# The last tile of the layer-1 projection normalised, rotated and split in three parts of heads

## What was changed

For the last tile (END, number 11) alone, the steps of squaring, summing, power, rotation and splitting are done in three parts: heads 0 to 7 (chunk 0), 8 to 15 (chunk 1) and the 4 heads of k (chunk 2). ACT squares the first two parts ahead of the third chunk's copy. The first transposing batch holds heads 0 to 9, so it waits for two parts; the second waits for all three. The program's other tiles keep their steps, and the loops of ACT and DVE end one or two turns earlier.

```diff
--- before.py
+++ after.py
@@ -1496,6 +1496,10 @@
             c.sem(n) for n in ("rotated", "high_ready", "parts_ready", "qkT_done", "qT_ready"))
         by_head = parts[:].rearrange("p (h s d) -> p h s d", s=2, d=DH)
         pairs = ((0, 0, AX_H), (1, AX_H, HEADS))
+        END = TILES - 1
+        thirds = ((0, 0, AX_H // 2), (0, AX_H // 2, AX_H), (1, AX_H, HEADS))
+        third_squared, third_ms, third_rms, third_rotated, third_high, third_low = (
+            c.sem(n) for n in ("third_squared", "third_ms", "third_rms", "third_rotated", "third_high", "third_low"))
 
         def heads(t):
             return qk[:, t % 2, :].rearrange("p (h d) -> p h d", d=DH)
@@ -1563,8 +1567,12 @@
                 for t in range(TILES + 1):
                     if t + 2 < TILES:
                         layer_norm_root(t + 2)
-                    if t:
+                    if 1 <= t < TILES:
                         head_norm_root(t - 1)
+                pool.wait_ge(rms_ready, END)
+                for n, (which, lo, hi) in enumerate(thirds):
+                    pool.wait_ge(third_ms, n + 1)
+                    pool.tensor_tensor(ms[:, 1, lo:hi], ms[:, 0, lo:hi], half[:, lo:hi], ALU.pow).then_inc(third_rms, 1)
 
             @block.tensor
             def _(pe):
@@ -1577,7 +1585,9 @@
                     last.then_inc(xT_done, 1)
 
                 def turn_qk(t, batch):
-                    if batch == 0:
+                    if t == END:
+                        pe.wait_ge(third_low, 2 + batch)
+                    elif batch == 0:
                         pe.wait_ge(parts_ready, t + 1)
                     if t or batch:
                         pe.wait_ge(qT_ready, 2 * t + batch)
@@ -1653,6 +1663,18 @@
                         act.wait_ge(qkT_done, 2 * t)
                     nc.scalar.activation(by_head[:, :, 0, :], heads(t), ACT.Copy).then_inc(high_ready, 1)
 
+                def square_third(n):
+                    which, lo, hi = thirds[n]
+                    act.wait_ge(copied, CHUNKS * END + n + 1)
+                    act.wait_ge(rotated, END)
+                    nc.scalar.activation(ra[:, lo:hi, :], heads(END)[:, lo:hi, :], ACT.Square).then_inc(third_squared, 1)
+
+                def high_third(n):
+                    which, lo, hi = thirds[n]
+                    act.wait_ge(third_rotated, n + 1)
+                    act.wait_ge(qkT_done, 2 * END)
+                    nc.scalar.activation(by_head[:, lo:hi, 0, :], heads(END)[:, lo:hi, :], ACT.Copy).then_inc(third_high, 1)
+
                 def copy_q(t, batch):
                     act.wait_ge(qkT_done, 2 * t + batch + 1)
                     if batch == 0:
@@ -1670,22 +1692,31 @@
                     if k >= len(soon):
                         act.wait_ge(w_in[k], 16)
                     nc.scalar.activation(wh[:, k, :], raw[k][:], ACT.Copy).then_inc(w_high, 1)
-                for t in range(TILES + 2):
-                    if t < TILES:
-                        copy_chunk(t, 0)
+                for t in range(TILES):
+                    copy_chunk(t, 0)
                     if t >= 2:
                         copy_q(t - 2, 0)
                     if t + 1 < TILES:
                         high_x(t + 1)
-                    if t < TILES:
-                        copy_chunk(t, 1)
+                    copy_chunk(t, 1)
                     if t >= 2:
                         copy_q(t - 2, 1)
-                    if 1 <= t <= TILES:
+                    if t:
                         high(t - 1)
-                    if t < TILES:
+                    if t < END:
                         copy_chunk(t, 2)
                         square(t)
+                square_third(0)
+                square_third(1)
+                copy_chunk(END, 2)
+                square_third(2)
+                copy_q(END - 1, 0)
+                copy_q(END - 1, 1)
+                high_third(0)
+                high_third(1)
+                copy_q(END, 0)
+                high_third(2)
+                copy_q(END, 1)
 
             @block.vector
             def _(v):
@@ -1715,11 +1746,14 @@
                     s.link(nc.vector.tensor_reduce(ms[:, 0, :], ra[:], AX.X, ALU.add))
                     nc.vector.tensor_scalar(ms[:, 0, :], ms[:, 0, :], 1.0 / DH, RMS_EPS, ALU.mult, ALU.add).then_inc(ms_ready, 1)
 
-                def rotate(t):
+                def tables(t):
                     v.wait_ge(rope_in[t % 2], 16 * (t // 2 + 1))
                     for n in range(2):
                         table = rope[:, t % 2, n * DH:(n + 1) * DH].rearrange("p (o d) -> p o d", o=1).to_broadcast([P, 2, DH])
                         s.add(nc.vector.tensor_tensor(turned[:, n], norm2[:, n], table, ALU.mult))
+
+                def rotate(t):
+                    tables(t)
                     of = heads(t)
                     v.wait_ge(rms_ready, t + 1)
                     s.link(nc.vector.tensor_tensor(of, of, ms[:, 1, :].rearrange("p (h o) -> p h o", o=1).to_broadcast([P, HEADS, DH]), ALU.mult))
@@ -1761,7 +1795,33 @@
                     s.add(nc.vector.tensor_copy(norm2[:, 1, :, lo:mid], norm2[:, 0, :, mid:hi]))
                     s.add(nc.vector.tensor_copy(norm2[:, 1, :, mid:hi], norm2[:, 0, :, lo:mid]))
                 s.settle()
-                for t in range(TILES + 1):
+                def mean_square_third(n):
+                    which, lo, hi = thirds[n]
+                    v.wait_ge(third_squared, n + 1)
+                    s.link(nc.vector.tensor_reduce(ms[:, 0, lo:hi], ra[:, lo:hi, :], AX.X, ALU.add))
+                    nc.vector.tensor_scalar(ms[:, 0, lo:hi], ms[:, 0, lo:hi], 1.0 / DH, RMS_EPS, ALU.mult, ALU.add).then_inc(third_ms, 1)
+
+                def rotate_third(n):
+                    which, lo, hi = thirds[n]
+                    of = heads(END)[:, lo:hi, :]
+                    v.wait_ge(third_rms, n + 1)
+                    s.link(nc.vector.tensor_tensor(of, of, ms[:, 1, lo:hi].rearrange("p (h o) -> p h o", o=1).to_broadcast([P, hi - lo, DH]), ALU.mult))
+                    s.add(nc.vector.tensor_tensor(ra[:, lo:hi, :], of, turned[:, 0, which:which + 1, :].to_broadcast([P, hi - lo, DH]), ALU.mult))
+                    for axis in range(2):
+                        lo_d = axis * DH // 2
+                        mid, hi_d = lo_d + DH // 4, lo_d + DH // 2
+                        for b, e, x, y in ((lo_d, mid, mid, hi_d), (mid, hi_d, lo_d, mid)):
+                            s.add(nc.vector.tensor_tensor(rb[:, lo:hi, b:e], of[:, :, x:y],
+                                                          turned[:, 1, which:which + 1, b:e].to_broadcast([P, hi - lo, e - b]), ALU.mult))
+                    s.settle()
+                    nc.vector.tensor_tensor(of, ra[:, lo:hi, :], rb[:, lo:hi, :], ALU.add).then_inc(third_rotated, 1)
+
+                def low_third(n):
+                    which, lo, hi = thirds[n]
+                    v.wait_ge(third_high, n + 1)
+                    nc.vector.tensor_tensor(by_head[:, lo:hi, 1, :], heads(END)[:, lo:hi, :], by_head[:, lo:hi, 0, :].bitcast(F32), ALU.subtract).then_inc(third_low, 1)
+
+                for t in range(TILES):
                     if t + 2 < TILES:
                         stats_of(t + 2)
                     if t:
@@ -1774,6 +1834,16 @@
                         low_x(t + 1)
                     if t:
                         low(t - 1)
+                mean_square_third(0)
+                mean_square_third(1)
+                tables(END)
+                rotate_third(0)
+                mean_square_third(2)
+                rotate_third(1)
+                low_third(0)
+                low_third(1)
+                rotate_third(2)
+                low_third(2)
 
 
 def axial_attention(c, m, keys, values, cat, early):
```

## The program it belongs to

```python
def rms_norm(x, g):
    xf = x.astype(jnp.float32)
    return (xf * lax.rsqrt(jnp.mean(xf * xf, -1, keepdims=True) + RMS_EPS)).astype(x.dtype) * g

def mixer_axial(x, w_in, q_norm, k_norm, w_out, ang_row, ang_col):
    B, S, _ = x.shape
    q, k, v = jnp.split(x @ w_in, [C_Q, C_Q + C_KV], axis=-1)      # 1024, 256 and 256 columns
    q = rms_norm(q.reshape(B, S, AX_HEADS, HEAD_DIM), q_norm)      # 16 heads of 64
    k = rms_norm(k.reshape(B, S, AX_KV_HEADS, HEAD_DIM), k_norm)   # 4 heads of 64
    v = v.reshape(B, S, AX_KV_HEADS, HEAD_DIM)
    hd = HEAD_DIM // 2
    q = jnp.concatenate([apply_rope(q[..., :hd], ang_row), apply_rope(q[..., hd:], ang_col)], axis=-1)
    k = jnp.concatenate([apply_rope(k[..., :hd], ang_row), apply_rope(k[..., hd:], ang_col)], axis=-1)
    return blocked_attention(q, k, v) @ w_out
```

## Baseline

| | |
|---|---|
| time, median of 3 runs | 3666.42 us (3663.82 to 3667.58) |
| the profiled execution: its own time | 3664.1 us |
| the profiled execution: span | 3662.2 us |
| busy: PE, DVE, ACT, POOL | 91%, 70%, 55%, 11% |
| mean granted TensorE clock | 0.954 of full speed |
| last tile: last multiplication starts | 1899.62 us |
| last tile: its store of q is issued | 1924.24 us |
| next stage: its first load is issued | 1929.13 us |

### Profiler output for the unedited kernel

The page is one execution under the profiler, slowest core; times in us unless marked ns, Lnnn a source line. Parts: engine busy times, 40 slices in busy tenths (PEclk is TensorE's granted clock), DMA queues, the critical chain, the costliest instruction groups (busy, mean ns, idle before and its releaser), DMA issues. The chain is left out here.

```text
span 3662.2 us, 52032 instructions
## 1 busy us (share of the span) xinstructions
PE 3321.3 (91%) x19000; PEld 2782.5 (76%) x19000; DVE 2546.5 (70%) x4038; ACT 2031.1 (55%) x2823; POOL 390.2 (11%) x313
## 2 busy tenths in 40 slices
PE   8995779599999999988987899989879999999993
PEld 7873468499999999976863456558769999999992
DVE  4988945776676766747766788875666676666765
ACT  3117842266666666643437788762246666666664
POOL 0000011101111111102210000000111111011102
PEclk9998889799999999998998999999889999999996
DMA  3001223577777877753322110013287777777764
GB/s 126 30 32 42 67 77 117 172 252 251 250 241 243 255 248 250 233 170 111 108 77 76 35 41 23 23 42 121 103 265 245 235 255 249 256 242 237 255 219 158
DMA packets 361096, 588.85 MB, mean 161 GB/s; under 512 B 17680, under 2 KB 284048, under 8 KB 359440
## 3 DMA queue, kind: packets, MB, share of 16 engines
q1 hardware_dynamic: 339728, 511.75, 41.7%
q0 software_dynamic: 14336, 50.34, 6.3%
q10 hardware_dynamic: 6912, 25.17, 1.7%
HBM read 505.42 MB, written 78.64 MB: 159 GB/s over the span
## 5 line engine op out<-in xcount | busy, mean ns | idle before, releaser
L1251 PE MATMUL h_ps<-xT,high 128*128 128x384 f32 x3584 | 1067.1, 360 | 2.8 <-DVE xT L1373 2.8
L1369 DVE TENSOR_TENSOR low<-raw,high 128x2048 fp32r<-128x2048 f32 x384 | 877.0, 2285 | 155.0 <-ACT high L1313 148.1
L1252 PE MATMUL h_ps<-xT,low 128*128 128x192 f32 x3584 | 905.8, 253 | 0.0
L1313 ACT ACTIVATE high<-raw 128x2048 fp32r<-128x2048 f32 x384 | 734.7, 1914 | 283.7 <-PE yp_ps L1284 175.8
L1252 PEld LDWEIGHTS h_ps<-xT,low 128*128 128x128 f32 x3584 | 685.2, 191 | 1.3
L1251 PEld LDWEIGHTS h_ps<-xT,high 128*128 128x128 f32 x3584 | 676.2, 189 | 5.1 <-issue 3.6
L1429 DVE TENSOR_TENSOR gate_up<-h_ps,cross 128x384 f32<-128x384 f32 x256 | 142.8, 558 | 310.0 <-ACT cross L1332 306.3
L1332 ACT ACTIVATE cross<-h_ps 128x384 f32<-128x384 f32 x256 | 125.5, 490 | 278.0 <-PE h_ps L1255 277.9
L200 DVE SCALAR_TENSOR_TENSOR cat<-glu,taps,cat 128x272 f32<-128x272 f32 (+33 forms) x480 | 256.8, 607 | 0.0
L1928 DVE TENSOR_REDUCE col<-s_ps 128x1 f32<-128x1024 f32 (+1 forms) x192 | 200.5, 1044 | 62.8 <-PE s_ps L1874 62.3
L1971 ACT ACTIVATE p<-s_ps,col 128x1024 f32<-128x1024 f32 (+1 forms) x192 | 186.4, 971 | 57.9 <-DVE col L1928 57.8
(11 more groups left out here) (250 smaller groups left out, 6005.8 us busy)
## 6 DMA issues: line engine op xcount, KB each, us to landing
raw<-moe_w_gate SPq DMA_DIRECT2D x128, 1024.0 KB, 5.6
raw<-moe_w_up SPq DMA_DIRECT2D x128, 1024.0 KB, 8.0
raw<-moe_w_down SPq DMA_DIRECT2D x128, 1024.0 KB, 8.6
rows_x<-x ACTq DMA_DIRECT2D x24, 512.0 KB, 2.6
rows_acc<-ax ACTq DMA_DIRECT2D x24, 512.0 KB, 2.7
r<-rows_acc SPq DMA_DIRECT2D x24, 512.0 KB, 4.1
rows_qT_parts<-q_turned SPq DMA_DIRECT2D x12, 1024.0 KB, 4.0
q<-rows_qT_parts SPq DMA_DIRECT2D x24, 512.0 KB, 3.8
```

The source lines that it names most:

```text
L1251: nc.tensor.matmul(ps, wh[:, n, k, :], xT[:, u, k, :, :].rearrange("p s n -> p (s n)"), start=(k == 0), stop=False)
L1252: nc.tensor.matmul(ps[:, 0:SLOTS], wl[:, n, k, :], xT[:, u, k, 0, :], start=False, stop=False)
L1313: nc.scalar.activation(split_view(high, at), piece_view(at), ACT.Copy).then_inc(high_ready, 1)
L1369: nc.vector.tensor_tensor(split_view(low, at), piece_view(at), split_view(high, at).bitcast(F32), ALU.subtract).then_inc(low_ready, 1)
```

## A guess before measuring

The prediction took a chain of single steps to bound the stage's end; the new chain's step times summed to a store some 7 us earlier, all reaching the end, giving 3659.3 us, between 3656.0 and 3663.0.

## Timing with the edit

The kernel needs nearly the same time, 0.18% less.

| | before | after |
|---|---|---|
| median of 17 runs each | 3665.31 us | 3658.51 us (3655.76 to 3662.81) |
| ratio, with its 95% interval | | 0.9982 (0.9975 to 0.999) |
| profiled execution: span | 3662.2 us | 3659.3 us |
| last tile: start of the last chunk's copy into qk | 1900.33 | 1901.68 |
| last store of q issued | 1924.24 | 1918.53 |

What follows compares the result with a forecast made beforehand.

Steps and rivals of the forecast that it cites:

- the chain, and not an engine's throughput: Last tile, last multiplication to store: single steps set the pace, 22.2 us from DVE's sum to the store.
- The terms of the sum: Last tile's new path: first rotation at about 1901.2, first transposes at 1909.0, store at 1917.2, some 7 us earlier.
- POOL's power for eight heads: Power step of the last tile: about 1.7 to 2.0 us, from 0.55 for one column and 4.2 for twenty.
- an early start: Last tile's sums: DVE begins on two thirds of the heads at 1898.53, instead of idling 3.50 us.
- shorter links: Each step of the last tile's chain gets shorter: DVE about 0.69 us for 512 columns, against 1.49 for 1280.
- all of the 7 us reaches the end: Behind the stage's barrier nothing is changed, so the 7 us should reach the kernel's end.
- PE might keep its high clock: Last tile's transposes: PE, idle about 5 us instead of 12.27, might keep its clock, winning up to 2.4 us more.
- The order of ACT's program: Last tile: ACT writes the third part's high half (0.4 us) only after the first batch's copy (1.24 us).
- The rival: Later stages: mean grant 0.950 instead of 0.954, PE about 14 us longer, 3673 us; slower by over 0.2%: chance 0.04.

## Afterwards

### Why the prediction was right, and where it was off

The main cause of the 6.8 us is that the serial chain behind the stage's last multiplication became 7.06 us shorter, 16.85 us instead of 23.91 from the last chunk's copy to the last store of q, and that the next stage waits for that store. The prediction was a sum of that chain that ended in a store "some 7 us earlier", with a kernel time of 3659.3 us; 3658.51 was measured, 6.8 us below before. That the two times agree within 0.8 us is in part luck: the forecast took 7.1 us off 3666.42, the median of before in these runs was 3665.31, and the gain by the medians is known only as 3.7 to 9.2 us. What bears the account out is the length of the chain in the traces.

**That the chain, and not an engine's throughput, bounds the end of the stage: right.** DVE does more work in the changed stage, 197.54 us with 315 instructions instead of 196.06 with 300, and the stage is 6.1 us shorter all the same.

**The terms of the sum, one price for each link of the new chain: right within 0.2 us.** Counted from the last chunk's copy, the first rotation was put at 0.9 us and began at 0.82; the first batch of transposes at 8.7 and 8.60; the store at 16.9 and 16.85. The lengths for half as many columns, taken from DVE's 1.49 us for 1280 and 0.42 for 256, held: 512 columns took 0.69. The straight line through the first two has a fixed part of about 0.15 us. The Trainium skill, in the page VectorE: DVE Perf Modes, section The TRN2 errata, gives a measured fixed term of about 150 cycles per instruction and a clock of 0.96 GHz, which makes 0.16 us as an estimate from these two figures; the trace agrees with that cost. The same section of the Trainium skill advises tiles of 512 elements or more, which would have spoken against the parts of 256 columns. In this chain the waits that the parts cover are worth more: DVE's busy time grew by 1.5 us, and the chain became 7.06 us shorter. POOL's power for eight heads had been put at 1.7 to 2.0 us, from 0.55 for one column and a mean of 4.2 for twenty; it took 1.64, as the power that matters, the last tile's, takes 3.53 and not the mean.

**What the gain is made of.** The prediction named an early start and shorter links, without a price for each. The runs with the change made in part have them one by one. With only the squares and sums taken early the tail fell by 1.92 us, because the power still waited for the last head. With power and rotation in parts too it fell by another 2.62: the rotation began 0.82 us after the last chunk's copy instead of 5.13, as DVE no longer idled 1.46 us for the last square and 3.19 for the whole power, but 0.63 for the first part's power; and the rotation in parts then took 8.13 us instead of 6.49, as it has more instructions and the third part's sum among them. With the high and low halves and the transposes in parts it fell by the last 2.52: the first batch began 8.60 us after that copy instead of 11.83, as the third rotation and ACT's writing run beside other work, and about 0.7 us of this was lost again, as the second batch then waited for the third part. With all squares put behind the last chunk and the rest left in parts, the tail was 19.65 us, 2.80 longer: the early start is worth more where the rest is in parts, since the first part's rotation then needs nothing of the last chunk.

**That all of the 7 us reaches the end, as nothing behind the barrier is changed: off by 0.7 us.** From the issue of the last store to the next stage's first load 4.89 us went by before and 5.60 after, so that of the 7.06 us 6.35 reached the next stage in these traces. This is the step that missed. The DMA rows show what came between: in those 5.6 us one packet of an instruction queue moved beside the store, and the store landed after 4.5 us instead of 3.8. That the packet delayed the store is an association seen in five traces (the last section), not a separate trial.

**That PE might keep its high clock after a shorter idle time, for up to 2.4 us more: it didn't happen.** After 5.19 us of idleness the ten transposes took 2.40 us at a granted clock of 0.50, the lower of the two levels, as they had after 12.27 before the change. The sum did not count on it. A batch at the higher level took 1.31 us, so that 2.2 us would have been won on two batches.

**The order of ACT's program, which holds back the third part behind a copy of q: right.** The third rotation was done at 1912.03 and ACT wrote its high half at 1913.85. What another order would bring was not tried; a bound is in the rows, since the second batch may not begin before that copy is done, at 1913.95, and began at 1914.77: at most 0.82 us.

**The rival, a poorer clock for the later stages and 3673 us: no sign of it.** The mean grant of the profiled executions was 0.954 before and after. In the stages behind the change PE was busy for 1587.5 us instead of 1586.5, where the rival needed 14 us more in all.

### What to carry to other kernels

Where a stage ends in a barrier, as here, its last tile runs without the next tile's work beside it, and the sum of single latencies counts there, not the engines' busy shares. Cutting that one tile in parts pays by what each cut covers: here an early first step alone gave 1.92 us, and more than two thirds of the 7.06 came from carrying the same cut through all later steps, for 1.5 us more of DVE's busy time. A small gain in one stage is best shown by the span of that stage, since two stages that the diff does not touch moved by 1.1 and 2.4 us between the two executions.

### What the runs showed of the hardware that was not expected

**An instruction load beside a store.** From the issue of the last store to the next stage's first load, the DMA view of the kernel after (queue, kind, packets, MB, share of 16 engines; then the store with its time to landing):

```profile
q1 hardware_dynamic: 144, 1.05, 45.4%
q14 instruction: 1, 0.01, 0.8%
issues: line engine op xcount, KB each, median us to landing
rows_qT_parts<-q_turned SPq DMA_DIRECT2D x1, 1024.0 KB, 4.5
```

The same view of the kernel with the split into halves and the transposes whole again:

```profile
q1 hardware_dynamic: 144, 1.05, 50.9%
issues: line engine op xcount, KB each, median us to landing
rows_qT_parts<-q_turned SPq DMA_DIRECT2D x1, 1024.0 KB, 3.8
...
```

Two of the five kernels, the changed one and the one with all squares put behind the last chunk, have the instruction packet in this stretch, and their stores landed after 4.5 and 4.4 us; the other three have none and landed after 3.8. The store of the tile before, of the same size and also alone, had no such packet beside it in any of the five and landed after 3.8 or 3.9. The packet's time, 0.8% of 16 engines over 5.6 us, is 0.7 us of one engine, about the delay. The end of the changed kernel's store fits: from 1922.1 to 1922.7 us a single packet of it was started, which is what one engine behind the others would leave, but the view does not name the engine. Which engine's code it was, and whether moving it would give the 0.7 us back, was not tried.

**Two almost equal idle times of PE, two clocks.** In the kernel with all squares of the last tile put behind the last chunk PE idled 2.12 us ahead of the second batch of transposes of the tile before the last. The rows have the stretch and its length, the busy time of PE, PEld, DVE, ACT and POOL with their counts, the granted clock, the DMA share and GB/s:

```profile
1903.10:1905.10 2.00, 0.00 (x0) 0.00 (x0) 1.82 (x6) 2.00 (x4) 0.86 (x1) 1.00 0.00 0
1905.10:1907.60 2.50, 2.40 (x10) 2.00 (x10) 1.84 (x5) 0.02 (x1) 2.38 (x2) 0.50 0.00 0
```

In the kernel before PE had idled 2.08 us at the same place:

```profile
1901.10:1903.10 2.00, 0.00 (x1) 0.00 (x0) 1.06 (x1) 2.00 (x2) 0.00 (x0) 1.00 0.00 0
1903.10:1904.50 1.40, 1.31 (x10) 1.07 (x10) 1.05 (x4) 0.03 (x1) 0.68 (x1) 1.00 0.00 0
```

The granted clock fell to 0.50, 1.2 GHz, in the one and stayed at 1.00, 2.4 GHz, in the other, and the ten transposes took 2.40 and 1.31 us. The length of the idle time alone did not decide it: in the one the clock fell about 2.0 us into the idle time, just before the batch began at 1905.18 (between 1905.0 and 1905.2 us the mean grant was 0.75, ahead of it 1.00, behind it 0.50), and in the other it was still 1.00 after 2.08 us of idleness. There it fell too, in the same 0.2 us by its own trace (a mean of 0.59), but the batch had ended at 1904.49. So the batch came ahead of the fall in the one and behind it in the other. This batch lies off the path in both, as DVE was at work on the last tile.
